# Two unrolled GLA halves, their small products, gates and low-rank mixes placed between dense projection blocks with PSUM banks of their own

## Time and profile before

| | before |
|---|---|
| median of 3 runs | 1801.26 us (1798.07 to 1806.89) |
| profiled execution | 1800.42 us, span 1798.8 us |
| PE busy | 1659.5 us (92%) |
| PE weight load busy | 1260.0 us (70%) |
| DVE / ACT / POOL busy | 333.3 / 242.0 / 90.3 us |
| mean DMA rate | 227 GB/s |

### The profile page before, as it was taken

One profiled execution on the slowest core, in us unless ns is written; L12 is line 12 of the kernel. 1 busy time (PEld: TensorE's weight loads), 2 busy tenths in 40 slices (PEclk: granted clock), 3 DMA queues, 4 the chain that ended last, 5 costly groups with the idle time before them and its releaser, 6 DMA issues.

```text
span 1798.8 us, 44195 instructions
## 1 busy us (share of the span) xinstructions
PE 1659.5 (92%) x20093; PEld 1260.0 (70%) x20093; DVE 333.3 (19%) x764; ACT 242.0 (13%) x453; POOL 90.3 (5%) x113
## 2 busy tenths in 40 slices
PE   6688788787899999999998988999999999999997
PEld 3466677565677777777776767777777777777764
DVE  2222465521000003031221031000100001000002
ACT  2411211101000001121121021010100001101101
POOL 0000000052000000000000010000000000000170
PEclk9788887688999999998999988999999999999999
DMA  5122212059744334333333254999999999999995
GB/s 140 35 59 58 61 38 73 3 191 362 246 131 128 115 130 163 129 117 105 117 106 116 71 231 162 392 405 424 420 424 418 423 418 423 419 421 420 419 385 199
DMA packets 167264, 408.95 MB, mean 227 GB/s; under 512 B 9915, under 2 KB 95458, under 8 KB 167075
## 3 DMA queue, kind: packets, MB, share of 16 engines
q1 hardware_dynamic: 151398, 364.20, 53.1%
q0 software_dynamic: 10720, 35.35, 5.5%
q10 hardware_dynamic: 5084, 8.50, 1.4%
HBM read 373.07 MB, written 34.95 MB: 227 GB/s over the span
## 4 chain that ended last, share of the span: by engine, by line
PE 85%; DMA 6%; DVE 4%; issue 2%; ACT 2%; POOL 0%; ACTq 0%; SPq 0%; DVEq 0%; POOLq 0%
PE ps L508 29%; PE ps L1041 23%; PE ps L1065 11%; PE ps L863 5%; DMA xring<-in_moe_w 2%; PE ps L637 2%; DMA ring<-in_ffn_w 2%; PE ps L1070 2%; PE ps L532 1%; DMA ring<-in_ab_w_out 1%; PE ps L769 1%; PE ps L616 1%; PE ps L729 1%; PE ps L944 1%; PE ps L940 1%
## 5 line engine op out<-in xcount | busy, mean ns | idle before, releaser
L508 PE MATMUL ps<-hT,ring 128*128 128x288 f32 x1664 | 428.0, 419 | 38.2 <-ACT gx L1202 10.9
L1041 PEld LDWEIGHTS ps<-hx,xring 128*64 128x64 f32 x11264 | 429.9, 137 | 17.5 <-issue 17.4
L1041 PE MATMUL ps<-hx,xring 128*64 128x88 f32 x11264 | 433.2, 240 | 4.1 <-issue 3.2
L508 PEld LDWEIGHTS ps<-hT,ring 128*128 128x128 f32 x1664 | 326.1, 197 | 135.0 <-issue 34.6
L1065 PE MATMUL ps<-xring,gx_ 128*32 128x512 f32 x1440 | 211.3, 597 | 3.8 <-DMA xring<-in_moe_w 3.8
L1066 PE MATMUL ps<-xring,gx_ 128*32 128x512 f32 x480 | 211.1, 597 | 0.0
L1065 PEld LDWEIGHTS ps<-xring,gx_ 128*32 128x32 f32 x1440 | 58.0, 110 | 141.4 <-issue 134.1
L1456 DVE TENSOR_TENSOR gx_<-xsil,ps 128x352 f32<-128x352 f32 (+2 forms) x48 | 23.5, 491 | 370.2 <-PE ps L1041 370.2
L863 PE MATMUL ps<-gT,ring 128*128 (+1 forms) x352 | 85.6, 406 | 0.7 <-DVE gT L1456 0.7
L863 PEld LDWEIGHTS ps<-gT,ring 128*128 128x128 f32 x352 | 66.8, 190 | 19.5 <-DVE gT L1456 1.1
L508 PE MATMUL ps<-yR,ring 128*128 128x288 f32 x256 | 64.7, 415 | 6.8 <-DVE yR L1456 6.8
(11 more groups left out here) (397 smaller groups left out, 1404.7 us busy)
## 6 DMA issues: line engine op xcount, KB each, us to landing
xring<-in_moe_w SPq DMA_DIRECT2D x128, 1408.0 KB, 10.3
xring<-in_moe_w SPq DMA_DIRECT2D x48, 1536.0 KB, 11.5
ring<-in_ret_w_in SPq DMA_DIRECT2D x24, 1024.0 KB, 5.1
ring<-in_ffn_w SPq DMA_DIRECT2D x22, 1024.0 KB, 5.4
xring<-in_moe_w SPq DMA_DIRECT2D x16, 1024.0 KB, 11.0
ring<-in_ab_w_in SPq DMA_DIRECT2D x24, 512.0 KB, 3.8
y_rows<-yx POOLq DMA_DIRECT2D x33, 352.0 KB, 24.0
x_rows<-yx POOLq DMA_DIRECT2D x33, 352.0 KB, 24.7
```

Of the source, the lines that this page charges most:

```text
L508: ins = nc.tensor.matmul(out, w[:, k, c0:c0 + m], rhs[:, k, :], start=start and k == 0, stop=stop and k == ks - 1)
L1041: ins = nc.tensor.matmul(ps[m:m + 64, bank, c0 + c * CAP:c0 + (c + 1) * CAP], w[:, x, (b0 + c) * P + m:(b0 + c) * P + m + 64], hx[:, k, :] ...
```

```diff
-SMALL_LOADS = 8
+SMALL_LOADS = 11
...
+DENSE = [("gla", n) for n in range(8)] + [("rw", n) for n in range(3)] + [("gla", n) for n in range(8, 12)] + [("rw", n) for n in range(3, 6)]
...
+        gexp = sb("gexp", [P, 4, 2, T], L)
+        gx = sb("gx", [P, 8, T], L)
+        gf = sb("gf", [P, 2, 4, T], L)
+        gog = sb("gog", [P, 4, T], L)
+        gatt = sb("gatt", [P, 2, T], L)
+        gvt = sb("gvt", [P, 3, 3, P], L)
+        gst = sb("gst", [P, 11, P], L)
+        go = sb("go", [P, 2, 2, T], L)
...
-            with sp.Fori(0, 2) as i:
-                unit[1:] = [i, 6]
-                for c in (QA, KA):
+            for i in range(2):
+                for c in (QA + 128 * i, KA + 128 * i, VA + 256 * i, VA + 256 * i + 128):
+                    load(columns(W_IN, c, 128))
+            for c in (RB, KB, VB, OGA, OGA + 128, OGA + 256, OGA + 384):
+                load(columns(W_IN, c, 128))
+            for i in range(1, 4):
+                for c in (RB, KB, VB):
                     load(columns(W_IN, i * 128 + c, 128))
-                for c in (VA, VA + 128, OGA, OGA + 128):
...
...
             t["unit_used"].made(gemm(ps[:, 1, 0:T], s, 128, 256, hT))
             pe.wait_ge(sem["in_lora"], 16 * SMALL_LOADS)
             for k in range(KD):
-                ins = nc.tensor.matmul(ps[0:16, 2, 0:T], w_ga[:, k, :], hT[:, k, :], start=k == 0, stop=k == KD - 1)
+                m = C * (k % 4)
+                ins = nc.tensor.matmul(ps[m:m + 16, 2, 0:T], w_ga[:, k, :], hT[:, k, :], start=k < 4, stop=k >= 4, skip_group_check=True)
             t["ga_block"].made(ins)
+
+            def evacuated(n):
+
+                kind, m = DENSE[n]
+                pe.wait_ge(sem["gla_evac" if kind == "gla" else "rw_evac"], m + 1)
+
+            def block(n):
+
+                s = take()
+                if n >= 2:
+                    evacuated(n - 2)
+                t["unit_used"].made(gemm(ps[:, 6 + n % 2, 0:T], s, 0, 128, hT))
+
+            def lora_mix(j):
+
+                b = 3 * (j % 2)
+                nc.tensor.matmul(ps[:, b, 0:T], w_wa[0:64, j * P:(j + 1) * P], lora[0:64, 4, :], start=True, stop=True)
+                nc.tensor.matmul(ps[:, b + 1, 0:T], w_wa[64:128, j * P:(j + 1) * P], lora[64:128, 4, :], start=True, stop=True)
+                t["lora_mixed"].made(nc.tensor.matmul(ps[:, b + 2, 0:T], w_g[:, j * P:(j + 1) * P], lora[:, 5, :], start=True, stop=True))
+
+            def gla_scores(i):
+
+                t["gla_feats"].next(pe)
+                for h in range(2):
+                    for g, (g0, n) in enumerate(GROUPS):
+                        r = slice(64 * h, 64 * h + 64)
+                        ins = nc.tensor.matmul(ps[0:n, h, g0:g0 + n], gf[r, i, 1, g0:g0 + n], gf[r, i, 0, g0:g0 + n], start=True, stop=True)
+                t["gla_scores"].made(ins)
+
+            def gla_turns(i):
+
+                evacuated(4 * i + 3)
+                for g, (g0, n) in enumerate(GROUPS):
+                    for j, src in enumerate((gf[:, i, 3, g0:g0 + n], gx[:, 4 * i + 2, g0:g0 + n], gx[:, 4 * i + 3, g0:g0 + n])):
+                        ins = nc.tensor.transpose(ps[0:n, 2 + g, j * P:(j + 1) * P], src, K("ident"))
+                    t["gla_turned"].made(ins)
+
+            def gla_updates():
+
+                t["gla_vt"].next(pe, 3)
+                for g, (g0, n) in enumerate(GROUPS):
+                    for h in range(2):
+                        for c, q in chunk_parts(n):
+                            ins = nc.tensor.matmul(ps[64 * h:64 * h + 64, 2 + c, P * g:P * g + P],
+                                                   gvt[q, g, 0, 64 * h:64 * h + 64], gvt[q, g, 1 + h, :], start=True, stop=True)
+                t["gla_updates"].made(ins)
+
+            def gla_o(i):
+
+                t["gla_masked"].next(pe)
+                t["gla_states"].next(pe)
+                for h in range(2):
+                    r = slice(64 * h, 64 * h + 64)
+                    for g, (g0, n) in enumerate(GROUPS):
+                        nc.tensor.matmul(ps[:, h, g0:g0 + n], gvt[0:n, g, 1 + h, :], gatt[0:n, h, g0:g0 + n], start=True, stop=False, skip_group_check=True)
+                        for c in range(n // C):
+                            cc = g0 // C + c
+                            slot = cc if cc < 8 else 9
+                            ins = nc.tensor.matmul(ps[:, h, cc * C:(cc + 1) * C], gst[r, slot, :], gf[r, i, 2, cc * C:(cc + 1) * C],
+                                                   start=False, stop=c == n // C - 1, skip_group_check=True)
+                t["gla_o"].made(ins)
+
+            def gla_sums(i):
+
+                t["gla_osq"].next(pe)
+                for h in range(2):
+                    ins = nc.tensor.matmul(ps[:, 2 + h, 0:T], K("ones"), go[:, i, h, :], start=True, stop=True)
+                t["gla_osum"].made(ins)
+
+            block(0)
             t["gate_in"].next(pe)
             for j in range(2):
                 ins = nc.tensor.matmul(ps[:, 3 + j, 0:T], w_gate[:, j * P:(j + 1) * P], gaT[:, :], start=True, stop=True)
             t["gate_blocks"].made(ins)
+            block(1)
+            block(2)
+            block(3)
             t["lora_in"].next(pe)
-            for j in range(4):
...
+            lora_mix(0)
+            pe.wait_ge(sem["gate_out"], 1)
+            lora_mix(1)
+            block(4)
+            pe.wait_ge(sem["lora_out"], 1)
+            lora_mix(2)
+            pe.wait_ge(sem["lora_out"], 2)
+            lora_mix(3)
+            block(5)
             t["lora_out"].k = 4
             t["lora_out"].wait(pe)
-
...
...
+            gla_scores(0)
+            gla_turns(0)
+            block(6)
+            gla_updates()
+            block(7)
+            block(8)
+            gla_o(0)
+            block(9)
+            gla_sums(0)
+            gla_scores(1)
+            block(10)
+            t["gla_root"].next(pe)
+            gla_turns(1)
+            block(11)
+            gla_updates()
+            block(12)
+            block(13)
+            gla_o(1)
+            block(14)
+            gla_sums(1)
...
-            rw_block(0)
...
+            block(15)
+            rw_keys(5)
+            block(16)
             for p in range(4):
                 for h in range(2):
                     r = slice(64 * h, 64 * h + 64)
-                    ins = nc.tensor.matmul(ps[r, 3, 64 * p:64 * p + 64], rw_in[r, p, :], K("ident", 64 * h, 64)[r], start=True, stop=True)
+                    ins = nc.tensor.matmul(ps[r, 4, 64 * p:64 * p + 64], rw_in[r, p, :], K("ident", 64 * h, 64)[r], start=True, stop=True)
             t["rw_states_turned"].made(ins)
+            block(17)
             t["rw_states_put"].next(pe)
+            t["gla_root"].next(pe)
+            t["rw_kroot"].next(pe)
+            t["rw_evac"].next(pe, 6)
             rw_front(True, False)
-            t["rw_evac"].next(pe, 2)
-            t["rw_kroot"].next(pe)
...
-            act.dma_start(w_gate[:, :], a["gla_w_gate2"][0]).then_inc(sem["in_lora"], 16)
+            act.wait_ge(sem["psum_cleared"], 1)
+            for j in range(4):
+                act.dma_start(w_gate[C * j:C * j + 16, :], a["gla_w_gate2"][0]).then_inc(sem["in_lora"], 16)
...
-            t["gate_in"].made(A(gaT[:, :], ps[0:16, 2, 0:T], ACT.Copy))
+            t["gate_in"].made(A(gaT[:, :], ps[:, 2, 0:T], ACT.Copy))
+
+            def out(n):
+
+                t["unit_used"].next(act)
+                src = ps[:, 6 + n % 2, 0:T]
+                kind, m = DENSE[n]
+                if kind == "rw":
+                    A(rx[:, m % 3, :], src, ACT.Copy)
+                    t["rw_evac"].made(A(rp[:, m % 3, 1:T], ps[:, 6 + n % 2, 0:T - 1], ACT.Copy))
+                elif m >= 8:
+                    t["gla_evac"].made(A(gog[:, m - 8, :], src, ACT.Silu))
+                else:
+                    t["gla_evac"].made(A(gx[:, m, :], src, ACT.Copy, scale=0.125 if m % 4 == 0 else 1.0))
+
+            def lora_outs(j):
+
+                t["lora_mixed"].next(act)
+                b = 3 * (j % 2)
+                A(lw[:, j, :], ps[:, b, 0:T], ACT.Sigmoid, bias=V("rwkv_w0", j))
+                A(av[:, j, :], ps[:, b + 1, 0:T], ACT.Sigmoid, bias=V("rwkv_a0", j))
+                t["lora_out"].made(A(gv[:, j, :], ps[:, b + 2, 0:T], ACT.Copy))
+
+            def gla_turned():
+
+                for g, (g0, n) in enumerate(GROUPS):
+                    t["gla_turned"].next(act)
+                    t["gla_vt"].made(A(gvt[0:n, g, :, :], ps[0:n, 2 + g, 0:3 * P].rearrange("p (j v) -> p j v", j=3), ACT.Copy))
+
+            def gla_o(i):
+
+                t["gla_o"].next(act)
+                A(yT[:, 2 * i:2 * i + 2, :], ps[:, 0:2, 0:T], ACT.Copy)
+                t["gla_osq"].made(A(go[:, i, :, :], ps[:, 0:2, 0:T], ACT.Square))
+
+            def gla_root(i):
+
+                t["gla_osum"].next(act)
+                t["gla_root"].made(A(go[:, i, :, :], ps[:, 2:4, 0:T], ACT.Sqrt, bias=eps(EPS), scale=1.0 / P))
+
```

(158 more changed lines are left out.)

76 lines of the change are left out of this document (removed).

## The result

The changed kernel takes 1745.2 us (1737.73 to 1752.74, 4 runs) against 1799.66 us (1794.36 to 1806.89, 4 runs): ratio 0.9704, interval 0.9667 to 0.9742, so 54 us faster.

A forecast was written before the change was run, and what follows sets the result against it. The prediction took TensorE to bound the stretch before RWKV's front, and summed 28 us idle, 16 us clock and 6 us cheaper work to near 50 us, giving 1751 us, 8 times in 10 between 1739 and 1767.

The forecast's parts named there:

- TensorE bounds the stretch, and what it saves there passes to the end: Between 38 us and RWKV's front at 204.2 us everything hangs on TensorE, busy 133.2 of 166.2 us; savings reach the end.
- About 28 of 33 us idle go: TensorE's waits before RWKV's front, filled with the 18 dense blocks: about 28 of the 33 us idle disappear.
- ScalarE's chain of functions was to delay two or three early blocks: ScalarE's gate and decay functions, busy 23 of 38.5 us, should still hold back two or three early dense blocks.
- The clock gives 16 us: Gaps also cost clock: about 10 us in the 18 blocks, plus part of the small products; 16 us credited in all.
- Cheaper products and shorter ScalarE work give about 6 us: Column tiles of ga, state updates over 32 rows and shorter ScalarE work before RWKV's front: about 6 us.
- Weights are no limit, since the queues move only 68 GB/s: DMA queues move only 68 GB/s in the first stretch, so weight loading does not limit it.
- The first RWKV pair waits about 2 us more for VectorE: At RWKV's first pair, VectorE now does the two late norms, so the pair waits about 2 us more.
- The strongest way to the other side, the lower clock all through: Lower clock through the whole stretch doubles 111 us of work: front about 260 us, kernel 1857 us; slower given 0.01.

## Why the prediction was right

The main cause: TensorE, which sets the pace of this stretch, no longer waits in it. Its idle time between `ga`, the 16-column product for the gates, and the first products of RWKV (the front) fell from 33.0 to 1.0 us, since 18 dense blocks of 4 us, which depend on nothing but weights and the normed input, now stand where it used to wait for ScalarE's and VectorE's chains. Another 15 us are put down to the clock granted to TensorE, and 7 us to cheaper products. Together that is the measured 54 us (1799.66 to 1745.20).

- **TensorE bounds the stretch, and what it saves there passes to the end.** Right. The front of RWKV starts 54.1 us earlier, the span is 53.6 us shorter. That they match so well is in part luck: behind the front, where nothing was changed, the traces of eight kernels lie between 1580.9 and 1602.1 us.
- **About 28 of 33 us idle go.** They were 32.0. The largest part that a run isolates is the order of gates and mixes: with these put back ahead of the dense blocks in the changed kernel, on ScalarE and VectorE too, waits of 2.84, 1.28 and 11.29 us came back, the stretch from ga to the front grew by 20.0 us and the kernel took 1764.8 us. The later wait for the norm, with the weight loads written out, took 14.3 us off this stretch in the kernel before, and the cheaper products are 6.0 us in the changed one. The other 14.5 of 54.8 us (166.2 less 111.4) no run isolates; the waits of 4.64 us for the RWKV keys and of 3.3 us in four small ones are in it, and the trace shows them gone. The forecast held some back because ScalarE's chain of functions was to delay two or three early blocks. It delays none: between 29 and 149 us TensorE has no gap in the trace. ScalarE takes a block's result out of its bank between two functions of the chain, as at 46.69 and 51.09 us, in time for the block two places later.
- **The clock gives 16 us.** It gave 15. In the kernel before, matmuls without use put into the gaps raised the mean granted clock of the stretch from 0.83 to 0.93, brought the blocks behind the gaps from 4.6 to 4.9 us back to 4.0 us, and the kernel to 1782.1 us against 1803.5, with no wait taken away. The stretch got 13.6 us shorter and the traced span 14.7; the rest of the 21 us between the medians these two traces do not show. So a gap in front of a block cost more than its own length. The Trainium skill, in TensorE: Matmul & The Clock Gate, Part 1, says that "the default state is throttled, and activity releases the throttle"; by that rule the fillers should help, and the trace agrees (15.78 us for four blocks instead of 18.50). During GLA's output products the clock fell with TensorE shown busy, which this rule read plainly would not give; the last section has the rows.
- **Cheaper products and shorter ScalarE work give about 6 us.** The products gave 7.0 us: ga 4.05 to 1.16 us, the updates 2.93 to 0.89 us, twice. What ScalarE's shorter work gave no run shows. The Trainium skill, in TensorEngine Tiling, Key Properties, says that "Tiles operate independently"; the trace agrees, as the same 36 records, each over 32 rows instead of up to 128, take a third of the time, though the mean length of one stays 0.28 us: more of them overlap. But they are worth this only where no gap follows: put alone into the kernel before, they shortened the stretch by 2.3 us, and the time was the same within its interval (1800.2 against 1803.5 us), because the outputs of each half then waited 1.03 us for VectorE's state chain and ran more at the lower clock (22.1 us instead of 18.9). Made dearer again in the changed kernel, they cost 6.0 us of the stretch in the trace.
- **Weights are no limit, since the queues move only 68 GB/s.** The conclusion held in the changed kernel, whose only gap ends with ScalarE. The reason missed: a mean rate does not show a late issue. Between the two halves of GLA the kernel before had two waits on top of each other: one of 4.92 us for the norm, and one for weights behind it, since the load queue's hardware loop let the first three loads of the second half go only when the last block of the first was used. With the wait for the norm moved back alone, TensorE waited 4.16 us there for a load that was issued, with two others, only at 117.17 us, and the kernel took 1789.7 us. With the loops of the load queue written out as well it took 1780.1 us. The change writes them out too, which the forecast passed over. By the 4.16 us of that run, some 4 us could have stayed without it; this is an estimate, as the changed kernel was not run with the loops. The error did not reach the sum.
- **The first RWKV pair waits about 2 us more for VectorE.** This step missed: it does not wait for VectorE longer. VectorE ended the second late norm at 150.70 us, and TensorE's wait for it in the first pair is 0.33 us, as before. From the front to the next RWKV key product it takes 22.2 us (150.06 to 172.25) instead of 21.2 us (204.20 to 225.39), but only 0.2 us of that is idle time (4.95 instead of 4.71). The rest is busy time at a lower mean clock, 0.77 of full speed instead of 0.84. The forecast's sum of 28, 16 and 6 us has no term of its own for this wait, so the miss did not reach it.
- **The strongest way to the other side, the lower clock all through.** It did not come: 0.92 of full speed on average in the stretch. The lower level comes in two places, both at GLA's output products, see below.

The sum came out as 1751 us and the time as 1745.2 us. Of the 5.8 us between them, 4 are idle time that went beyond the 28 us, since no early block was held back; the clock gave 1 us less and the cheaper work 1 us more. Another 1.6 us are that the kernel before had a median of 1799.66 us beside the changed one, not the 1801.26 us from which the forecast counted. The changed kernel's own four runs lie between 1737.73 and 1752.74 us, so a difference of this size says little.

## What to carry to other kernels

Where small products with long chains on other engines stand between dense ones that need only weights, spread the dense ones over the chains' waits, give them PSUM banks of their own, and let the slow consumer (here the norm) run where nobody waits for it. Count a gap at its length plus what the products behind it lose at the lower clock: here 14 to 15 us on top of 32. Before a wait is moved, look in the load queue's timeline for what is issued late behind it, above all at the seams of hardware loops, and do not expect a cheaper product to pay in front of a wait that stays.

## What the runs showed of the hardware

The granted clock falls during GLA's output products even where no gap precedes them. In the changed kernel TensorE is busy in all of the stretches below (the first holds scores, transposes, three dense blocks and the updates, the second begins with the output products, most of them over 64 rows with 32 columns), yet the clock goes from 1.00 to a mean of 0.68:

```profile
70.00:85.00 15.00, 15.00 (x105) 11.71 (x104) 9.54 (x24) 6.71 (x10) 0.00 (x0) 1.00 0.39 105
```

```profile
85.00:101.00 16.00, 16.00 (x67) 13.27 (x66) 0.00 (x0) 2.09 (x5) 0.00 (x0) 0.68 0.13 34
```

```profile
85.34 1.08 PE L608 MATMUL ps<-gf,gst 64*128 64x32 f32 x8
...
89.16 1.91 PE L608 MATMUL ps<-gf,gst 64*128 64x32 f32 x8
```

A full clock is 2.4 GHz, and the lower level is 1.2: the same eight state products took 1.08 us at one and 1.91 us at the other. The dense block behind them paid too (6.09 us instead of 4.0 at 94.69 us). The second half repeats it (0.77 from 121 to 136 us). Whether the shape of these products is the reason was not tried.

Gaps lower it too. In the kernel before, the clock was back at 1.00 from 111 us on, TensorE went idle at 113.9 us, and the clock fell within that gap: 1.00 until 117 us, a mean of 0.74 to 118 us, then 0.50. The four blocks that began at 118.81 us ran at 0.50 until 124 us. With the gap filled, they took 15.78 us instead of 18.50.
